# A mixture-of-experts block on one core: the first gather moved into the routing stage, and the last stage's residual rows and normalization laid out anew

**Trace summary.** One profiled execution on the slowest core, in us unless ns is written; L12 is line 12 of the kernel. 1 busy time (PEld: TensorE's weight loads), 2 busy tenths in 40 slices (PEclk: granted clock), 3 DMA queues, 4 the chain that ended last, 5 costly groups with the idle time before them and its releaser, 6 DMA issues. The chain is left out here.

```text
span 1794.4 us, 24776 instructions
## 1 busy us (share of the span) xinstructions
PE 1562.7 (87%) x7251; PEld 1248.4 (70%) x7252; DVE 1074.0 (60%) x1241; ACT 738.0 (41%) x895; POOL 276.9 (15%) x289
## 2 busy tenths in 40 slices
PE   1999799995369999917999999999999999998664
PEld 1787688863257777716888888888888888886321
DVE  6664422225565776854374546878687746666498
ACT  2331311115321121223364546867576736665232
POOL 0001300013020202221010010110000101010395
PEclk9999899997679999958999999999999999999787
DMA  7573234402535579774494667979799858777495
GB/s 278 227 275 142 106 110 160 141 36 70 184 107 209 176 179 229 202 190 179 153 375 166 248 261 275 406 275 409 276 409 359 331 207 329 282 281 277 168 351 196
DMA packets 137397, 414.13 MB, mean 231 GB/s; under 512 B 14593, under 2 KB 39425, under 8 KB 134274
## 3 DMA queue, kind: packets, MB, share of 16 engines
q1 hardware_dynamic: 101138, 313.26, 48.4%
q0 software_dynamic: 18688, 58.77, 9.5%
q10 hardware_dynamic: 17520, 41.42, 6.0%
HBM read 338.16 MB, written 75.25 MB: 230 GB/s over the span
## 5 line engine op out<-in xcount | busy, mean ns | idle before, releaser
L1570 DVE TENSOR_TENSOR wx_lo<-stage,wx_hi 128x1024 fp32r<-128x1024 f32 x384 | 443.4, 1219 | 88.4 <-ACT wx_hi L1505 88.4
L1505 ACT ACTIVATE wx_hi<-stage 128x1024 fp32r<-128x1024 f32 x384 | 374.4, 1051 | 22.0 <-ACT yo L1519 22.0
L636 PE MATMUL h_ps<-u_hi,w_in_hi 128*128 128x512 f32 x384 | 161.8, 421 | 22.7 <-DVE u_lo L449 12.1
L1634 PE MATMUL gate_ps<-wx_hi,xe_hi 128*128 128x512 f32 x376 | 148.7, 396 | 7.4 <-DVE xe_lo L1575 4.9
L1646 PE MATMUL y_ps<-wx_hi,h_hi 128*128 128x512 f32 x376 | 147.1, 391 | 8.4 <-DVE h_lo L1580 8.4
L1634 PE MATMUL up_ps<-wx_hi,xe_hi 128*128 128x512 f32 x376 | 151.2, 402 | 0.0
L638 PE MATMUL h_ps<-u_hi,w_in_lo 128*128 128x512 f32 x384 | 151.1, 394 | 0.0
L637 PE MATMUL h_ps<-u_lo,w_in_hi 128*128 128x512 f32 x384 | 151.1, 393 | 0.0
L1635 PE MATMUL gate_ps<-wx_lo,xe_hi 128*128 128x512 f32 x376 | 147.3, 392 | 0.0
L1636 PE MATMUL gate_ps<-wx_hi,xe_lo 128*128 128x512 f32 x376 | 147.3, 392 | 0.0
L1636 PE MATMUL up_ps<-wx_hi,xe_lo 128*128 128x512 f32 x376 | 147.1, 391 | 0.0
(11 more groups left out here) (237 smaller groups left out, 2778.3 us busy)
## 6 DMA issues: line engine op xcount, KB each, us to landing
stage<-in_w_exp SPq DMA_DIRECT2D x384, 512.0 KB, 7.4
slots<-in_w_ada SPq DMA_DIRECT2D x48, 512.0 KB, 6.4
y_dram<-yo ACTq DMA_DIRECT2D x47, 512.0 KB, 6.6
slots<-in_conv_t SPq DMA_DIRECT2D x16, 1024.0 KB, 4.8
y_dram<-zero_i SPq DMA_DIRECT2D x8, 2048.0 KB, 11.7
w_raw<-in_w_in SPq DMA_DIRECT2D x24, 512.0 KB, 6.1
x_raw<-in_xT SPq DMA_DIRECT2D x8, 1024.0 KB, 6.4
mix_spill<-slots ACTq DMA_DIRECT2D x16, 512.0 KB, 3.1
```

Source lines behind the costliest of these rows:

```text
L636: nc.tensor.matmul(h_ps[n % NHB][:], h, u_hi[:, k, at], start=(k == 0), stop=False)
L1505: nc.scalar.activation(w_hi[:, i, :], stage[:, i, :], ACT.Copy).then_inc(hi_done[matrix], 1)
L1570: nc.vector.tensor_tensor(out=w_lo[:, i, :], in0=stage[:, i, :], in1=w_hi[:, i, :].bitcast(f32), op=ALU.subtract).then_inc(lo_done[matrix], 1)
L1634: nc.tensor.matmul(out, x_hi[:, k, :], w_hi[:, i, at], start=(k == 0), stop=False)
```

**Timings so far.**

- three runs: 1796.42, 1793.91, 1796.87 us, median 1796.42 us
- profiled execution: 1796.04 us, span 1794.4 us
- busy over the span: PE 87%, PEld 70%, DVE 60%, ACT 41%, POOL 15%
- routing stage's end: last VectorE instruction at 791.1 us; DMA moves bytes until about 794.5 us; first instructions of the expert stage from 799.2 us
- expert stage's start: weights' high parts on ACT 800.57 to 808.2 us, low parts on DVE 801.65 to 810.8 us, first gate product at 816.39 us
- expert stage's end: last `wx_lo` on DVE at 1655.48 us, 4.63 us for four; DMA share 0.79 from 1640 to 1660 us, 0.07 (26 GB/s) from 1660 to 1680 us
- last stage, VectorE per tile: `zo<-f_ps,g_row` 1.22, `zo<-zo,xa` 1.25 (2.47 to 2.49 in three of the last tiles), two `stats` 1.29, `mv` 0.21, `rstd` 0.16, `nmr` 0.21, `zo<-zo,ln_b` 1.21 us
- last stage, late tiles: `zo<-f_ps,g_row` starts at 1773.07 and 1780.19 us, 7.12 us apart
- last stage, other engines per tile: GpSimd `zo<-zo,ln_g` 2.34 to 2.52 us and two gathers 0.94 to 1.97 us each; ScalarE 1.24 + 0.30 + 0.70 us; TensorE 3.4 us at full clock
- last stage, clock and DMA: granted clock 0.77, 0.91, 0.83 and DMA share 0.97, 0.96, 0.88 in the 20 us stretches from 1710, 1730 and 1750 us

**Reference program.**

```python
mix = jnp.concatenate([ya, yb], axis=-1) @ w_out[l] + b_out[l]
x = _layer_norm(DEEPNORM_ALPHA * x + (1.0 + g1) * mix, ln1_g[l], ln1_b[l])
u2 = x * (1.0 + sc2) + sh2
# _grouped_moe: two experts per token, blocks of 128 tokens of one expert:
#   xb = x_pad[tok];  h = silu(xb @ wg[e]) * (xb @ wu[e]);  out = h @ wd[e]
#   y[token] += weight * out
f = _grouped_moe(u2, w_router, router_bias, w_gate[l], w_up[l], w_down[l])
x = _layer_norm(DEEPNORM_ALPHA * x + (1.0 + g2) * f, ln2_g[l], ln2_b[l])
# _layer_norm: (x - mean) * rsqrt(mean((x - mean)**2) + 1e-5) * g + b
```

**Change tried.** Two buffers and two semaphores of the expert stage (`xg`, `ids`, `ids_in`, `xg_in`) become persistent, and the routing stage uses the same `xg` as its `u2`. GpSimd fetches the first block's list and issues its gather at the end of the routing stage, ahead of its wait for the x1 stores. The last stage's residual rows `xa` are sixteen separate tiles: four of their own and the twelve pieces of `stage`, all loaded by SyncE in the expert stage; the last stage itself loads none. Its norm is written anew: the row sum comes with the residual add, ScalarE squares the centred row and sums it, VectorE does (z + shift) * g and then times rstd plus b, and GpSimd only gathers. The result goes to its own buffers `no`, and is stored one tile later than before.

```diff
--- before.py
+++ after.py
@@ -769,7 +769,7 @@
         xt = [sb(f"xt{n}", [P, D]) for n in range(2)]
         z = xt
         x1 = [sb(f"x1{n}", [P, D]) for n in range(2)]
-        u2 = [sb(f"u2{n}", [P, D]) for n in range(2)]
+        u2, ids, ids_in, xg_in = (persist[n] for n in ("xg", "ids", "ids_in", "xg_in"))
         b_mix = x1[1][0:1, :]
         u2T = sb("u2T", [P, KD, P])
         stats = sb("stats", [P, 2, 6])
...
@@ -1241,8 +1241,16 @@
                 store_x1(t)
             send(NBATCH - 1)
             pool.wait_ge(scatter, 16 * 2 * NT)
+            pool.sem_inc(paced, 1)
+            pool.dma_start(ids[0][:], list_dram[0:P, :]).then_inc(ids_in, 16)
             for half in range(2):
                 pool.wait_ge(u2_out[half], 16 * NT // 2)
+            pool.wait_ge(tr_done, NT - 1)
+            pool.wait_ge(ids_in, 16)
+            pool.sem_inc(paced, 1)
+            nc.gpsimd.indirect_dma_start(out=u2[0][:], out_offset=None, in_=u2_dram,
+                                         in_offset=bass.IndirectOffsetOnAxis(ap=ids[0][:, 0:1], axis=0)).then_inc(xg_in[0], 16)
+            for half in range(2):
                 pool.wait_ge(x1_out[half], 16 * NT // 2)
 
         @block.tensor
...
@@ -1364,7 +1372,7 @@
         stage, stage_in = persist["stage"], persist["stage_in"]
         w_hi = sb("wx_hi", [P, NPIECE, PC], f32r)
         w_lo = sb("wx_lo", [P, NPIECE, PC], f32r)
-        xg = [sb(f"xg{n}", [P, D]) for n in range(2)]
+        xg, ids, ids_in, xg_in = (persist[n] for n in ("xg", "ids", "ids_in", "xg_in"))
         x_hi = sb("xe_hi", [P, KD, P], f32r)
         x_lo = sb("xe_lo", [P, KD, P], f32r)
         sg = sb("sg", [P, DE])
...
@@ -1470,14 +1475,17 @@
 
             for dst, row in ((ln_g, ROW_G2), (ln_b, ROW_B2)):
                 sp.dma_start(dst[:], rows[row:row + 1, :].broadcast_to([P, D])).then_inc(s_rows, 16)
-            for n in range(NBUF):
-                sp.dma_start(xa[n][:], x1_dram.rearrange("(t p) d -> t p d", p=P)[n]).then_inc(xa_in[n], 16)
+            for t in range(NT):
+                if t >= NBUF:
+                    i = t - NBUF
+                    sp.wait_ge(lo_done[i // NPM], (NE - 1) * NPM + i % NPM + 1)
+                sp.dma_start(xa[t], x1_dram.rearrange("(t p) d -> t p d", p=P)[t]).then_inc(xa_in, 16)
 
         @block.gpsimd
         def _(pool):
             def fetch(b, q, half, at, first=False):
 
-                src = list_dram[0:P, :] if isinstance(at, int) else list_dram[bass.ds(at, P), :]
+                src = list_dram[bass.ds(at, P), :]
                 if not first:
                     pool.wait_ge(xT_done, b - 1)
                 pool.sem_inc(paced, 1)
...
@@ -1488,7 +1496,6 @@
                                              in_offset=bass.IndirectOffsetOnAxis(ap=ids[half][:, 0:1], axis=0)).then_inc(xg_in[half], 16)
 
 
-            fetch(0, 0, 0, 0, first=True)
             fetch(1, 0, 1, pool.value_load(tab_off[0:1, 1:2], min_val=0, max_val=NE * SEQ - P), first=True)
             with pool.Fori(1, NB // 2) as q:
                 for half in range(2):
...
@@ -1687,11 +1694,13 @@
         ya = [sb(f"ya{n}", [P, D]) for n in range(NBUF)]
         yb = [sb(f"yb{n}", [P, D]) for n in range(NBUF)]
         zo = [sb(f"zo{n}", [P, D]) for n in range(NBUF)]
-        stats = sb("stats2", [P, 2, 6])
-        mv = [sb(f"mv2{n}", [P, 2]) for n in range(2)]
-        root = sb("root2", [P, 1])
+        no = [sb(f"no{n}", [P, D]) for n in range(NBUF)]
+        total = [sb(f"total{n}", [P, 1]) for n in range(2)]
+        shift = [sb(f"shift{n}", [P, 1]) for n in range(2)]
+        spread = [sb(f"spread{n}", [P, 1]) for n in range(2)]
+        squares = sb("squares", [P, D])
+        root = [sb(f"root2{n}", [P, 1]) for n in range(2)]
         rstd = [sb(f"rstd2{n}", [P, 1]) for n in range(2)]
-        nmr = [sb(f"nmr2{n}", [P, 1]) for n in range(2)]
         eps_col = sb("eps2", [P, 1])
         diag = [[sb(f"diag{n}{j}", [P, P]) for j in range(2)] for n in range(NBUF)]
         row_ps = ctx.enter_context(nc.psum_tensor("row_ps", [P, D], f32))
...
@@ -1717,20 +1725,6 @@
         block = ctx.enter_context(nc.Block())
         x1_t = x1_dram.rearrange("(t p) d -> t p d", p=P)
         out_t = out.rearrange("(t p) d -> t p d", p=P)
-
-        @block.sync
-        def _(sp):
-            with sp.Fori(1, NT // NBUF) as r:
-                for n in range(NBUF):
-                    src = x1_t[bass.ds(r * NBUF + n, 1)].rearrange("a p d -> (a p) d")
-                    sp.wait_ge(z_done, (r - 1) * NBUF + n + 1)
-                    sp.dma_start(xa[n][:], src).then_inc(xa_in[n], 16)
-
-        def gain(pool, t):
-
-            n = t % NBUF
-            pool.wait_ge(n_norm, t + 1)
-            nc.gpsimd.tensor_tensor(out=zo[n][:], in0=zo[n][:], in1=ln_g[:], op=ALU.mult).then_inc(n_half, 1)
 
         @block.gpsimd
         def _(pool):
...
@@ -1747,7 +1741,6 @@
             for t in range(NT):
                 if t + NBUF < NT:
                     gather(t + NBUF)
-                gain(pool, t)
 
         @block.scalar
         def _(act):
...
@@ -1758,24 +1751,25 @@
                     ins = nc.scalar.activation(diag[t % NBUF][j][:], ident[:], ACT.Copy, scale=w_all[:, j, t:t + 1])
                 ins.then_inc(diag_done, 1)
 
+            def store(t):
+                act.wait_ge(n_done, t + 1)
+                act.dma_start(out_t[t], no[t % NBUF][:]).then_inc(stored[t % NBUF], 16)
+
             for t in range(NBUF - 1):
                 weights(t)
             for t in range(NT):
                 n = t % NBUF
                 if t + NBUF - 1 < NT:
                     weights(t + NBUF - 1)
+                act.wait_ge(mean_done, t + 1)
+                nc.scalar.activation(squares[:], zo[n][:], ACT.Square, bias=shift[t % 2][:, 0:1],
+                                     accum_out=spread[t % 2][:, 0:1]).then_inc(stat_done, 1)
                 act.wait_ge(stat_done, t + 1)
-                if t:
-                    act.wait_ge(rstd_done, t)
-                nc.scalar.activation(root[:], mv[t % 2][:, 1:2], ACT.Sqrt, bias=eps_col[:, 0:1]).then_inc(root_done, 1)
-                act.wait_ge(nmr_done, t + 1)
-                nc.scalar.activation(zo[n][:], zo[n][:], ACT.Identity, scale=rstd[t % 2][:, 0:1],
-                                     bias=nmr[t % 2][:, 0:1]).then_inc(n_norm, 1)
-                if t:
-                    act.wait_ge(n_done, t)
-                    act.dma_start(out_t[t - 1], zo[(t - 1) % NBUF][:]).then_inc(stored[(t - 1) % NBUF], 16)
-            act.wait_ge(n_done, NT)
-            act.dma_start(out_t[NT - 1], zo[(NT - 1) % NBUF][:]).then_inc(stored[(NT - 1) % NBUF], 16)
+                nc.scalar.activation(root[t % 2][:], spread[t % 2][:], ACT.Sqrt, scale=1.0 / D, bias=eps_col[:, 0:1]).then_inc(root_done, 1)
+                if t >= 2:
+                    store(t - 2)
+            store(NT - 2)
+            store(NT - 1)
             for n in range(NBUF):
                 act.wait_ge(stored[n], 16 * NT // NBUF)
 
...
@@ -1795,35 +1789,36 @@
             link(nc.vector.tensor_copy(g2_row[:], row_ps[:]))
             dve.wait_ge(s_rows, 32)
 
-            def bias(t):
+            def finish(t):
                 n = t % NBUF
+                dve.wait_ge(root_done, t + 1)
+                nc.vector.reciprocal(rstd[t % 2][:], root[t % 2][:]).then_inc(rstd_done, 1)
+                dve.wait_ge(rstd_done, t + 1)
                 dve.wait_ge(n_half, t + 1)
-                nc.vector.tensor_tensor(out=zo[n][:], in0=zo[n][:], in1=ln_b[:], op=ALU.add).then_inc(n_done, 1)
+                nc.vector.scalar_tensor_tensor(out=no[n][:], in0=no[n][:], scalar=rstd[t % 2][:, 0:1], in1=ln_b[:],
+                                               op0=ALU.mult, op1=ALU.add).then_inc(n_done, 1)
 
             for t in range(NT):
                 n = t % NBUF
                 dve.wait_ge(f_done, t + 1)
+                nc.vector.tensor_tensor(out=zo[n][:], in0=f_ps[t % 2][:], in1=g2_row[:], op=ALU.mult).then_inc(fg_done, 1)
+                dve.wait_ge(fg_done, t + 1)
+                if t == 0:
+                    dve.wait_ge(xa_in, 16 * NT)
+                nc.vector.scalar_tensor_tensor(out=zo[n][:], in0=zo[n][:], scalar=1.0, in1=xa[t], op0=ALU.mult, op1=ALU.add,
+                                               accum_out=total[t % 2][:, 0:1]).then_inc(z_done, 1)
+                dve.wait_ge(z_done, t + 1)
+                if t >= 2:
+                    dve.wait_ge(stat_done, t - 1)
+                nc.vector.tensor_scalar(shift[t % 2][:], total[t % 2][:], -1.0 / D, None, ALU.mult).then_inc(mean_done, 1)
+                if t:
+                    finish(t - 1)
+                dve.wait_ge(mean_done, t + 1)
                 if t >= NBUF:
                     dve.wait_ge(stored[n], 16 * (t // NBUF))
-                nc.vector.tensor_tensor(out=zo[n][:], in0=f_ps[t % 2][:], in1=g2_row[:], op=ALU.mult).then_inc(fg_done, 1)
-                dve.wait_ge(fg_done, t + 1)
```

(35 more changed lines are left out.)

**Predicted.** The prediction took VectorE to bound the last stage: sixteen tiles at 5.45 us make 87 us in place of 100.7, giving back 13 to 14 us, plus 0.5 us at the routing end; forecast 1783 us, range 1777 to 1789.

**After the run.** The kernel now needs 0.79% less time.

The changed kernel takes 1783.35 us (median of four runs, 1782.39 to 1783.57) against 1795.16 us of the kernel before (four runs): a ratio of 0.9921, with a 95% interval of 0.9899 to 0.9943. It is 11.8 us faster. The profiled executions span 1781.7 and 1794.4 us, 12.7 us apart, and the two stretches that the change touches went opposite ways.

A forecast was written before the change was run, and what follows sets the result against it.

The forecast's parts named there:

- The main cause: Last stage: VectorE sets the pace, at 5.89 us a tile before the change and 5.45 us after it.
- The size of it: Last stage: about 5.35 us a tile, 5.45 with gaps; sixteen tiles make 87 us, giving back 13 to 14 us.
- The late tiles' add: Last tiles of the last stage: residual add takes 2.48 us in place of 1.25 where GpSimd's product runs beside it.
- The residual rows: Last stage: transfers permit the shorter step, as 0.5 MB of 2 MB per tile moves to the expert stage's end.
- The first gather ahead: Routing end: first gate product some 4 us earlier, closing barrier delayed by nearly as much; 0.5 us counted as gain.
- The blocks between: Expert blocks between the two changed stretches: they do not change.
- The way to the slower side: Last stage: TensorE at 1.2 GHz needs 6.9 us a tile; with 4 us of barrier about 1808 us; slower chance 0.03.

**Why the prediction came out near the time, and where its steps failed.**

The forecast was 1783 us with 1777 to 1789, and the kernel takes 1783.35. That it came so near is luck: the gain of the last stage was counted some 4 us too small, and the first fetch and gather ahead of the barrier, counted as 0.5 us of gain, cost 4 to 5 us. The two errors cancelled.

**The main cause, right.** The gain comes from the last stage, where VectorE sets the pace: its new sequence needs 83.05 us for sixteen tiles where the old one, with GpSimd's and ScalarE's passes in its chain, needed 100.64. With the old arithmetic alone put back, residual rows still preloaded, the stage took 100.62 us and the kernel 1799.98; with the new arithmetic and the residual loads back in the stage it took 83.04. So the new arithmetic, in which GpSimd only gathers, carries all of it. By the steps between tiles, the first gives 0.8 us, twelve of 5.89 us that became 5.18 give 8.5, two late ones of 7.12 give 3.9, and the last tile's chain, from its first product, 4.4 (11.01 us became 6.66). Of the 0.71 us per step, 0.36 is the wait for ScalarE's root that is gone, 0.17 are shorter instructions, and 0.18 closer starts. The add held beside GpSimd's product, three times in the last tiles, was 3.7 of the 17.6 us.

**The size of it, wrong.** The prediction counted 5.45 us a tile and 13 to 14 us in all; measured are 5.18 and 17.6. It summed durations and added 0.1 us of gaps. The gaps are there, 0.11 us at the three places where an instruction waits for the one before it, and the durations are 5.38 us, since the sum costs a read of 0.08 us. What the sum had at nothing is the overlap: at the four other places an instruction starts 0.07 to 0.09 us before its predecessor's recorded end, 0.31 us in all. Over sixteen tiles the 0.27 us between 5.45 and 5.18 make the 4 us.

**The late tiles' add, right.** The add of 2.48 us in place of 1.25 in the last tiles was put down to GpSimd's product beside it. A product of GpSimd that nothing needs, added to the changed kernel, stretched VectorE's pass from 1.28 to 3.54 us and the stage from 83.05 to 103.5 us. The Trainium skill has the mechanism, in "SBUF — State Buffer", section "SBUF: two separate sides": GpSimd and a VectorE operation with two SBUF inputs contend for one pair of ports while GpSimd reads SBUF, the holder keeps it for its whole instruction, and "the other fully blocks". The traces agree: the held instruction ended 1.08 us after GpSimd's, in both kernels, and the one that reads PSUM was not held. The held pass is recorded as begun 0.03 us ahead of GpSimd's product, so that recorded starts this close don't tell which of the two gets the ports.

**The residual rows, wrong as an enabler.** The forecast had the transfers permit the shorter step because half a megabyte per tile moves out of the stage, where the DMA share was 0.96 before. With the loads back in the stage the step stayed at 5.18 us and the engines moved 416 GB/s. The share near one at 358 GB/s was no ceiling. The Trainium skill, "DMA: Bandwidth & Descriptors", section "Where 436 GB/s comes from", puts the ceiling of the ports at 435 GB/s; 416 lies under it. The same section says of transfers between HBM and SBUF that the HBM side, some 358 GB/s, binds; the 416 GB/s went past that, and the measurement decides.

**The first gather ahead, wrong.** The prediction counted a gain of 0.5 us: some 4 us of earlier work against some 4 us by which the closing barrier slips. The first half was right: from the expert stage's start to the first gate product 12.8 us pass in place of 17.2. But the stage starts 8.1 us later, so that the gate comes 3.7 us later, 0.4 of it from a later routing end. Counted were the fetch of 3.1 us and the issue of 1 to 2. The fetch took 4.7 us, its load was issued 1.9 us after the time at which GpSimd had been at its drain before, and the drain took 6.84 us in place of 5.29, a term that the forecast had at nothing. With the first fetch put back alone the gate came 4.3 us sooner from the same routing end, the last stage's first product at 1690.17 in place of 1695.42 us, and the kernel took 1779.1 us. With the fetch and gather still ahead and the old arithmetic put back, the last stage was as long as before, and the kernel took 4.2 us more than the kernel before. With only the list ahead the gate still came 2.5 to 3.6 us later than with neither, counted from the routing end (one execution): the list is most of the loss, and the gather's issue ahead of the barrier, which leaves the 12.8 us as they are, is the rest.

**The blocks between, not quite unchanged.** The forecast left them out. From the first gate product to the last stage's first product they took 875.3 us in place of 874.2, and 875.0 to 875.7 in all five kernels with a fetch ahead, against 874.4 with the first fetch put back. In the changed kernel half a microsecond of it passes in the first gate products: from the first of them to the first `up` product 8.43 us in place of 7.90.

**The way to the slower side did not come.** It was TensorE at 1.2 GHz through the last stage, at 6.9 us a tile, setting the pace. TensorE was granted 0.92 of its 2.4 GHz from 1690 to 1710 us and 1.00 from there to 1770 us, where before it had 0.77 to 0.91 from 1710 us on. In the last stage it waited 16.9 us in all for VectorE, and 2.7 for gathers in place of 16.8. The forecast's own terms for this case (sixteen tiles of 6.9 us in place of 100.7 us, and 4 us of barrier) give 1810 us and not 1808.

What stays open: why the drain of GpSimd takes 5.3 us, and 6.8 with a gather just issued, and whether a fetch without a wait in front of the barrier could keep the 4.4 us between the stage's start and the gate. Neither was tried. Nor was GpSimd's product taken out of the old arithmetic by itself; its 3.7 us are read from the durations.

**What to carry to other kernels.**

Work moved ahead of a barrier is not free because the engine idles there: it is free only if that engine is not the last to arrive, and GpSimd's fetch of a list, which waits for a round trip and is then drained, was the last. Where VectorE sets the pace, count its own instructions and its waits first, then look for GpSimd arithmetic beside its two-input operations, before looking at the transfers; take a DMA share near one as a limit only if the step is seen to wait for it.

**What was not expected of the hardware.**

- GpSimd's drain at the end of the routing stage took 5.29 us though its last arithmetic or issue lay 8 us back, and 6.84 us right after a gather's issue began, 1.00 us of it that issue; VectorE's drain took 0.02 us.
- The same list fetch took 3.2 us from issue to the next step at the expert stage's start and 4.7 us at the routing stage's end (795.43 to 800.16 us), where the other kernels had 3.3 to 5.5 us.
- A VectorE pass held by GpSimd ends 1.08 us after GpSimd's instruction, though it is recorded as begun long before: most of its 3.54 us is the wait.
- In the last stage's tiles, before and after the change, a VectorE instruction starts 0.07 to 0.09 us before its predecessor's recorded end; where it waits for that predecessor's semaphore, it starts 0.03 to 0.04 us after it. The accumulator read that a sum costs is 0.08 us.
